# A decoder block on eight cores: the last tile of the down projection in two halves, its norm four chunks at a time, norm sums at another place in the entry, the first shift split

## The chip, the cores and the metric

The kernel runs as one program on the 8 NeuronCores of one Trainium2 chip. Each core computes 2048 tokens of the output with its own copy of the weights and without talking to the others; cores 0 to 3 lie on one die, 4 to 7 on the other. The metric is the device time of the slowest core in microseconds, as the median of several runs. Engines are called by name: TensorE (PE in the profile) multiplies, VectorE (DVE) and ScalarE (ACT) work elementwise, GpSimd (POOL) issues the weight loads, SyncE (SP) the loads and stores of activations.

## The reference, cut to what matters

```python
def rmsnorm(x, g):                       # over the 1024 channels
    y = x * lax.rsqrt(jnp.mean(x * x, axis=-1, keepdims=True) + EPS)
    return y * g

mod = c @ w_ada + b_ada
sh1, sc1, gt1, sh2, sc2, gt2 = split(mod, 6)
h = rmsnorm(x, g_pre_mix) * (1.0 + sc1) + sh1
u_pool, u_x, u_b, u_c, z_a, z_b = split(h @ w_in)            # six times 1024 channels
pg = causal_multiscale_pool(u_pool)      # window means over 2, 4, 8, 16 tokens, less u_pool
y_a = einsum('bsgc,gcd->bsgd', pg, w_pool) * pool_scale
y_b = (u_b * causal_dwconv(u_c * u_x, conv_w, conv_b)) @ w_bout
merged = sigmoid(z_a) * y_a + sigmoid(z_b) * y_b
x = x + gt1 * rmsnorm(merged @ w_o, g_post_mix)
h = rmsnorm(x, g_pre_ffn) * (1.0 + sc2) + sh2
gate, val = split(causal_dwconv(h @ w_up, ffn_conv_w, ffn_conv_b))   # twice 2816 channels
ff = (gelu(gate) * val) @ w_down
x = x + gt2 * rmsnorm(ff, g_post_ffn)
```

Batch 2, 8192 tokens, 1024 channels, feed-forward width 2816, all inputs float32.

## The kernel before, in words

Activations lie with channels on the 128 partitions and tokens along the free axis: 1024 channels are 8 chunks (`NCH`), 2816 are 22 (`NFF`). A core takes its 2048 tokens in two groups (`g` = 0, 1) of 1024 plus 17 tokens of history, and a group in three tiles (`n` = 0, 1, 2) with borders `TB` at 0, 357, 699, 1041; the output leaves out the first 17, so output tiles are 340, 342, 342 wide. Weights stream as bf16 through a ring of 13 slots; GpSimd issues the load of block i when the last matmul group that reads block i-13 is done (`final_group`).

Every engine runs a list written out by hand, strictly in order, and waits on semaphores that count named events. `take` gives each matmul group one of eight PSUM banks in turn, so a group waits until the bank of the group eight before it has been emptied (`FREED`). Sums of squares over channels are matmuls against a matrix of ones (`ones(which, g, n)`: 1 is the norm ahead of the mixer, 2 behind it, 3 ahead of the feed-forward, 4 behind it); `rs` turns them into a reciprocal root by Ln and Exp on ScalarE; `prenorm_x` and `prenorm_h` (VectorE, ScalarE) make h, `postnorm` scales by the root, and then by the gate while adding to x.

Three places matter here.

**The first projections of group 0.** The pool projections (`P`) run on h before its shift is known. Then ScalarE (L714) and VectorE (L1076) write h again with scale and shift, chunks 0 to 3 and 4 to 7 of each tile, VectorE masks the history (`mask`, L921), and the `ZA` projections read it. `u_evac` (L600) brings pool chunks out of PSUM into two buffers `U`, by the parity of the chunk; `window_sums` (L937 to L956) reads them on VectorE. The buffer of chunk 7 is the one that chunk 5 uses. Before, VectorE does the sums of chunk 5, then the shift of the three tiles; ScalarE evacuates chunks 6 and 7 after its shift of each tile.

**The entry of group 1.** While TensorE runs the down projection of group 0 (`down`, L415; 22 matmuls a chunk and tile), SyncE streams x of group 1 through one buffer `XST`, tile by tile (`stream`, L1233); each tile is loaded when VectorE has read the one before. ScalarE squares it (L595), TensorE sums it (`ones(1, 1, n)`), and it is normed. Down goes chunk by chunk up to chunk 3 and then tile by tile (`TAILC` = 4), which lets the norm of a finished tile (`ones(4, 0, n)`, squares at L683 and L1020, `postnorm4` at L985 and L989) run beside the next.

**The end of group 1.** The same list without a next group. Behind the last down matmul stand the last squares, the sum, the root, and the norm of tile 2 in eight chunks. SyncE stores tiles 0 and 1 whole (L1239) and tile 2 by chunks (L1260).

Of the kernel before, what the change touches and what calls it, by code (L numbers as in the profile page):

```python
# [13 lines left out]
NCH = 8  # L14
# [9 lines left out]
NTILE = 3  # L24
NV, NM, NO = NT - XV, NT - XM, NT - XO
# [80 lines left out]

def final_group(tag):
# [13 lines left out]
    return ("dn", g, x[1], NTILE - 1)  # L121


def emit(known):
# [16 lines left out]
    with ExitStack() as es:  # L141
# [31 lines left out]
        def span(n, first):  # L173
            return max(TB[n], first), TB[n + 1]
# [11 lines left out]
        def xs(n, c, first):  # L186
            lo, hi = span(n, first)
            base = NCH * TB[n] + c * (TB[n + 1] - TB[n]) - TB[n]
            return X[:, base + lo:base + hi]
# [139 lines left out]
        def _(e):  # L329
# [88 lines left out]

            e.wait_ge(*INIT.at("ones"))
# [5 lines left out]
            for g in range(NG):  # L425
# [113 lines left out]

                e.wait_ge(*GB.at(g, FS - 1))  # L540
# [7 lines left out]
                for c in range(3, NCH - TAILC):  # L548
                    for n in range(NTILE):
                        down(g, c, n)  # L550
                        if g + 1 < NG and (c, n) == (3, 0):
                            ones(1, g + 1, 0)
                for n in range(NTILE):
                    for c in range(NCH - TAILC, NCH):
                        down(g, c, n)
                        if n == 0 and c == 7 and g + 1 < NG:
                            ones(1, g + 1, 1)
                        if n >= 1 and c == 3 + n:
                            ones(4, g, n - 1)
                        if n == 2 and c == 6 and g + 1 < NG:  # L560
                            ones(1, g + 1, 2)
                if g == NG - 1:
                    ones(4, g, NTILE - 1)

        @block.scalar
        def _(e):
# [110 lines left out]
            def squares4(g, n):  # L677
                if n >= 1:
                    e.wait_ge(*FULL.at("ss", 4, g, n - 1))
                for c in range(NCH):  # L680
                    if c % 4 != 3:
                        e.wait_ge(*of_dn(g, c, n).at("dn", g, c, n))
# [17 lines left out]
            for g in range(NG):  # L700

                if g == 0:
# [8 lines left out]
                    for n in range(NTILE):  # L711
# [120 lines left out]
                more = g + 1 < NG  # L832
                e.wait_ge(*GB.at(g, NFF - 1))
                for c in range(NCH - TAILC):
                    for n in range(NTILE):
                        evac4(g, c, n)
                        if more and (c, n) == (2, 0):
                            squares1(g + 1, 0)
                        if more and (c, n) == (3, 0):
                            rs(1, g + 1, 0, RSA[0])  # L840
                            prenorm_h(1, g + 1, 0, 0, 0)
                for n in range(NTILE):
                    for c in range(NCH - TAILC, NCH):
                        evac4(g, c, n)
                        if more and n == 0 and c == 6:
                            squares1(g + 1, 1)
                        if more and n == 2 and c == 4:
                            squares1(g + 1, 2)
                        if n >= 1 and c == 3 + n:
                            rs(4, g, n - 1, RSB[(n - 1) % 2])  # L850
                        if more and n == 2 and c == 6:
                            rs(1, g + 1, 2, RSA[0])
                    squares4(g, n)
                    if more and n == 0:
                        rs(1, g + 1, 1, RSA[1])
                        prenorm_h(1, g + 1, 1, 0, 0)
                    if more and n == 2:
                        prenorm_h(1, g + 1, 2, 0, 0)
                if not more:
                    e.wait_ge(*XR.at(4, g, 0, NCH - 1))  # L860
                    rs(4, g, NTILE - 1, RSB[0])

        @block.vector
        def _(e):
# [63 lines left out]
            def window_sums(g, c):  # L928
# [4 lines left out]
                for st in range(p + 1):  # L933
# [4 lines left out]
                                    ALU.add).then_inc(*PL.on(g, c, st))  # L938
                    e.wait_ge(*PL.at(g, c, st))
# [75 lines left out]
            def square4(g, n):  # L1015
                if n >= 1:
                    e.wait_ge(*FULL.at("ss", 4, g, n - 1))
                for c in (3, 7):
                    e.wait_ge(*of_dn(g, c, n).at("dn", g, c, n))
# [3 lines left out]
            def postnorm4(g, n, k0=0, k1=NCH + 1):  # L1023
                if k0 == 0:
                    if g == 0 and n == 0:
                        e.wait_ge(*DERS.at(3))
                    for c in range(NCH):
                        e.wait_ge(*of_dn(g, c, n).at("dn", g, c, n))
                for c in range(k0, k1):
                    postnorm(4, g, n, c, lambda k: os4(k, n), RSB[n % 2], 24, XO)  # L1030

            def taps(g, f, v, i):
# [6 lines left out]
                else:  # L1039
                    e.wait_ge(*A1.at(g, f, v, 1))  # L1040
                    e.scalar_tensor_tensor(a[:, :], r[:, 0:NO], prm(C_FW + ch), a[:, :], ALU.mult,  # L1041
                                           ALU.add).then_inc(*A1.on(g, f, v))

# [17 lines left out]
            for g in range(NG):  # L1061

                if g == 0:
# [8 lines left out]
                    window_sums(g, 5)  # L1072
                    for n in range(NTILE):
# [282 lines left out]
```

## Time and profile before

| | |
|---|---|
| median of three runs | 1030.83 us |
| profiled execution, its own time | 1031.4 us |
| its span, core 7, the slowest | 1029.9 us |
| spans of the eight cores | 1021.1 to 1029.9 us |
| TensorE busy | 972.8 us, 94% of the span |
| VectorE busy | 673.1 us, 65% |
| ScalarE busy | 527.5 us, 51% |
| chain that ended last | 88% TensorE, 4% DMA, 3% VectorE, 2% issue |

The span runs from the first to the last instruction of a core; the execution's own time is somewhat longer. TensorE's busy share includes matmuls that follow each other in a pipeline, so what costs time is where it is idle, where the granted clock is low, and what lies before its first and behind its last matmul. The rows below come from the trace of the profiled execution; all times are microseconds from the start of a core's span.

### The profile page before, as it was taken

To read this page: it belongs to the slowest core of one execution; us is meant where nothing else is said; L and a number is where in the kernel's file an instruction comes from. 1 tells how busy PE (TensorE), PEld (TensorE's weight loads), DVE (VectorE), ACT (ScalarE), POOL (GpSimd) and SP (SyncE) were. 2 spreads that over 40 slices of the span, in tenths; PEclk is the share of its full clock that TensorE was granted. 3 is DMA by queue.
4 is the path that set the end of the run, shared out by engine and by line. 5 is a ranking of instruction groups with operands and counts; after the bars stand their busy time and mean duration, and the time that the engine had idled before them with its cause. 6 is when DMAs were issued, how large, how long until landed. Compare 5 with 4: busy or idle time off the path is not lost.

```text
span 1029.9 us, 19582 instructions; the slowest of 8 cores (1021.1 to 1029.9 us)
## 1 busy us (share of the span) xinstructions
PE 972.8 (94%) x6912; PEld 645.9 (63%) x6912; DVE 673.1 (65%) x992; ACT 527.5 (51%) x969; POOL 89.7 (9%) x175
## 2 busy tenths in 40 slices
PE   2689999999999999999899999999999999999993
PEld 1456666666666666666566666666666666666661
DVE  4687354535755998994359775453575599899146
ACT  3453322235587887864445322223557788885131
POOL 3110211100101011001010010000010100000000
PEclk9789999999999999999899999999999999999997
DMA  9998699811764675318589929550186463331225
GB/s 226 170 171 140 96 173 157 131 20 22 110 116 59 110 115 86 57 29 161 128 134 222 221 39 164 87 83 1 22 121 105 70 109 52 56 58 30 43 41 123
DMA packets 29391, 104.44 MB, mean 101 GB/s; under 512 B 3312, under 2 KB 6512, under 8 KB 27760
## 3 DMA queue, kind: packets, MB, share of 16 engines
q0 software_dynamic: 24336, 86.06, 52.6%
q1 hardware_dynamic: 4960, 17.12, 6.5%
q8 instruction: 58, 0.95, 0.4%
q14 instruction: 37, 0.30, 0.1%
HBM read 176.57 MB, written 8.39 MB: 180 GB/s over the span
## 4 chain that ended last, share of the span: by engine, by line
PE 88%; DMA 4%; DVE 3%; issue 2%; ACT 1%; POOL 0%; DVEq 0%; ACTq 0%; SPq 0%; POOLq 0%
PE ps L347 75%; PE ps L415 13%; DMA ring<-w_ada 3%; DMA aS<-xT 1%; DVE aG L937 1%; DVE aT L898 1%; PE ps L355 1%; DVE aS L985 1%; ACT aH L595 0%; ACT L571 0%; DVE aS L974 0%; POOL aX L1216 0%; ACT aH L698 0%; ACT L617 0%; DVE aH L1076 0%
## 5 line engine op out<-in xcount | busy, mean ns | idle before, releaser
L347 PE MATMUL ps<-aH,ring 128*128 128x342 bf16 (+1 forms) x4416 | 660.4, 309 | 8.3 <-ACT aH L698 3.5
L347 PEld LDWEIGHTS ps<-aH,ring 128*128 128x128 bf16 x4416 | 428.6, 97 | 225.8 <-issue 9.0
L415 PE MATMUL ps<-aG,ring 128*128 128x342 bf16 (+1 forms) x1056 | 155.5, 309 | 0.0
L415 PEld LDWEIGHTS ps<-aG,ring 128*128 128x128 bf16 x1056 | 103.3, 98 | 51.1
L347 PE MATMUL ps<-aG,ring 128*128 128x342 bf16 x768 | 119.0, 307 | 2.8 <-ACT aS L617 2.3
L347 PEld LDWEIGHTS ps<-aG,ring 128*128 128x128 bf16 x768 | 74.0, 97 | 41.1 <-issue 4.1
L629 ACT ACTIVATE aS<-ps 128x342 f32<-128x342 f32 x156 | 62.4, 454 | 29.3 <-PE ps L347 29.1
L1107 DVE TENSOR_TENSOR aS<-ps,aS 128x342 f32<-128x342 f32 (+1 forms) x48 | 24.7, 515 | 53.9 <-PE ps L347 53.9
L937 DVE TENSOR_TENSOR aG<-aG 128x1040 f32<-128x1040 f32 (+3 forms) x40 | 49.5, 1237 | 14.1 <-ACT aG L600 11.6
L985 DVE TENSOR_TENSOR aS<-aS,aT 128x342 f32<-128x342 f32 (+1 forms) x96 | 48.2, 510 | 14.6 <-ACT aT L574 14.6
L617 ACT ACTIVATE aS<-ps 128x342 f32<-128x342 f32 x48 | 21.1, 458 | 68.5 <-PE ps L347 65.0
L629 ACT ACTIVATE aG<-ps 128x342 f32<-128x342 f32 x108 | 44.2, 455 | 22.5 <-PE ps L347 22.0
L1013 DVE COPY aS<-ps 128x342 f32<-128x342 f32 (+1 forms) x24 | 12.3, 512 | 66.3 <-PE ps L415 66.3
L753 ACT ACTIVATE aS<-ps 128x342 f32<-128x342 f32 (+1 forms) x48 | 21.9, 457 | 62.4 <-PE ps L347 62.4
L989 DVE SCALAR_TENSOR_TENSOR aX<-aS,der,aX 128x342 f32<-128x342 f32 (+1 forms) x96 | 53.7, 570 | 0.0
L347 PE MATMUL ps<-aH,ones 128*128 128x342 bf16 (+1 forms) x144 | 28.5, 348 | 23.8 <-ACT aH L595 19.2
L758 ACT ACTIVATE aS<-aS,prm_s 128x1026 f32<-128x1026 f32 x16 | 19.9, 1245 | 59.6 <-DVE aS L1107 59.6
L974 DVE TENSOR_TENSOR aS<-ps,aS 128x342 f32<-128x342 f32 x48 | 24.6, 513 | 34.8 <-PE ps L347 29.3
L1212 POOL DMA_DIRECT2D ring<-w_up x44 | 23.2, 528 | 274.4 <-PE ps L347 268.5
L1037 DVE SCALAR_TENSOR_TENSOR aS<-aS,prm_s 128x1024 f32<-128x1024 f32 x36 | 44.6, 1280 | 2.2 <-ACT aS L643 2.2
L1212 POOL DMA_DIRECT2D ring<-w_in x48 | 25.7, 544 | 221.5 <-PE ps L347 115.7
L1041 DVE SCALAR_TENSOR_TENSOR aS<-aS,prm_s 128x1024 f32<-128x1024 f32 x36 | 44.6, 1279 | 0.0
(88 smaller groups left out, 904.3 us busy)
## 6 DMA issues: line engine op xcount, KB each, us to landing
ring<-w_in POOLq DMA_DIRECT2D x48, 512.0 KB, 19.7
ring<-w_up POOLq DMA_DIRECT2D x44, 512.0 KB, 9.0
ring<-w_ada POOLq DMA_DIRECT2D x24, 512.0 KB, 21.6
ring<-w_down POOLq DMA_DIRECT2D x32, 352.0 KB, 5.1
yT<-aX SPq DMA_DIRECT2D x3, 1368.0 KB, 17.4
ring<-w_bout POOLq DMA_DIRECT2D x8, 512.0 KB, 10.8
ring<-w_o POOLq DMA_DIRECT2D x8, 512.0 KB, 7.8
aX<-xT POOLq DMA_DIRECT2D x2, 1368.0 KB, 15.3
```

What stands on the lines that cost most here:

```text
L347: m = e.matmul(ps[:, 0:cols], l, r, start=i == 0, stop=i == len(pairs) - 1)
L415: m = e.matmul(ps[:, 0:wide(n, XO)], wd(g, c, f), gb(f, n), start=f == 0, stop=f == NFF - 1)
L629: e.activation(part(RR[s][v], n, XM), bank("up", g, f, v, n)[:, 0:wide(n, XM)], AF.Copy).then_inc(*RE.on("up", g, f, v, n))
L753: e.activation(part(UX[c % 2], n, XV), bank("ux", g, c, n)[:, 0:wide(n, XV)], AF.Copy).then_inc(*UXE.on("ux", g, c, n))
L937: e.tensor_tensor(dst[:, lo:NT], src[:, lo:NT], src[:, lo - sh:NT - sh], ALU.add).then_inc(*PL.on(g, c, st))
L974: e.tensor_tensor(TMPB[i % 2][:, 0:w], bank("bo", g, n, c)[:, 0:w], SIGB[i % 4][:, 0:w], ALU.mult).then_inc(*BM.on("bo", g, n, c))
L985: e.tensor_tensor(ov(c), ov(c), rst[:, 0:w], ALU.mult).then_inc(*ON.on(which, g, n, c))
L989: e.scalar_tensor_tensor(x, ov(c - 1), der(scol + c - 1), x, ALU.mult, ALU.add).then_inc(*XR.on(which, g, n, c - 1))
L1037: e.scalar_tensor_tensor(a[:, :], r[:, 1:1 + NO], prm(C_FW + 44 + ch), a[:, :], ALU.mult, ALU.add).then_inc(*A1.on(g, f, v, 1))
L1041: e.scalar_tensor_tensor(a[:, :], r[:, 0:NO], prm(C_FW + ch), a[:, :], ALU.mult, ALU.add).then_inc(*A1.on(g, f, v))
L1107: e.tensor_tensor(part(VV[s], n, XV), bank("uc", g, c, n)[:, 0:wide(n, XV)], part(UX[s], n, XV), ALU.mult).then_inc(*VE.on("uc", g, c, n))
L1212: e.dma_start(out=RING[s][:, 0:cols], in_=dr[wname][b]).then_inc(*WL[s].on(tag, by=16))
```

## The change

In the last group the last output tile (342 columns) becomes two of 171 for chunks 3 to 7: tiles 3 and 4 in `LO` and `HI`, in the order `LAST` = 0, 1, 3, 4. Chunks 0 to 2 stay whole (`whole`), eight groups of them being started as before on the first 17 of 22 hidden chunks. `down_last` then runs chunks 3 to 7 tile by tile, so chunk 3 too is now with the tiles, and each tile's sums come after the second chunk of the next. The norms of tiles 3 and 4 gate first (`gate_last`) and multiply by the root afterwards (`norm_last`), each operation over four chunks at once. SyncE stores tile 3 in one piece and tile 4 in two of four chunks.

In the entry of group 1, `ones(1, 1, 1)` goes from behind down chunk 7 of tile 0 to behind chunk 4 of tile 1; ScalarE squares that x tile after down's squares of tile 0; `ones(4, 0, n-1)` comes after chunk 5 for both tiles; VectorE norms x tile 1 ahead of down's tile 0 and does the latter in two parts.

In group 0, VectorE shifts tile 0 and masks ahead of the window sums of chunk 5, and tiles 1 and 2 between their steps. ScalarE evacuates chunk 6 with its shifts and the three tiles of chunk 7 after the first two sigmoids.

```diff
+LO = (0, 357, 699, 699, 870)
+HI = (357, 699, 1041, 870, 1041)
+LAST = (0, 1, 3, 4)
...
+def whole(c, n):
+    return min(n, NTILE - 1) if c < 3 else n
...
+            def down_last(g):
+                early = [(c, n) for c in range(3) for n in range(NTILE)][:8]
+                e.wait_ge(*GB.at(g, FS - 1))
+                for c, n in early:
+                    down(g, c, n, 0, FS)
+                e.wait_ge(*GB.at(g, NFF - 1))
+                for c, n in early:
+                    down(g, c, n, FS, NFF)
+                down(g, 2, 2)
+                for i, n in enumerate(LAST):
+                    for c in range(3, NCH):
+                        down(g, c, n)
+                        if i >= 1 and c == 4:
+                            ones(4, g, LAST[i - 1])
+                ones(4, g, LAST[-1])
...
                     for c in range(NCH - TAILC, NCH):
                         down(g, c, n)
-                        if n == 0 and c == 7 and g + 1 < NG:
+                        if n == 1 and c == 4:
                             ones(1, g + 1, 1)
-                        if n >= 1 and c == 3 + n:
+                        if n >= 1 and c == 5:
                             ones(4, g, n - 1)
...
+            def norms_last(g):                       # ScalarE
+                for c in range(3):
+                    for n in range(NTILE):
+                        evac4(g, c, n)
+                for i, n in enumerate(LAST):
+                    for c in range(3, NCH):
+                        evac4(g, c, n)
+                        if i >= 1 and c == 4:
+                            if i >= 3:
+                                e.wait_ge(*XR.at(4, g, LAST[i - 3], NCH - 1))
+                            rs(4, g, LAST[i - 1], RSB[(i - 1) % 2])
+                    squares4(g, n, LAST[i - 1])
+                e.wait_ge(*XR.at(4, g, 1, NCH - 1))
+                rs(4, g, LAST[-1], RSB[1])
...
                         if n == 0:
                             e.wait_ge(*PGR.at(g, 4))
-                            e.wait_ge(*PGR.at(g, 5))
                         u_evac(g, 6, n)
-                        u_evac(g, 7, n)
                     for p in range(4):
                         for n in range(NTILE):
                             for c in (2 * p, 2 * p + 1):
                                 if c == 0:
                                     e.wait_ge(*HD.at(1, g, NTILE - 1))
                                 sig_a(g, c, n)
+                            if p == 0 and n == 0:
+                                e.wait_ge(*PGR.at(g, 5))
+                                for m in range(NTILE):
+                                    u_evac(g, 7, m)
...
+            def gate_last(g, n):                     # VectorE
+                e.wait_ge(*SQA.at(4, g, n))
+                e.wait_ge(*SQD.at(4, g, n))
+                for c in range(NCH):
+                    e.wait_ge(*of_dn(g, c, whole(c, n)).at("dn", g, c, whole(c, n)))
+                w = HI[n] - LO[n]
+                for k in range(2):
+                    o = four(OF[:, :], k, LO[n] - XO, HI[n] - XO)
+                    gate = DER[:, 24 + 4 * k:28 + 4 * k].rearrange("p (c o) -> p c o", o=1).to_broadcast([128, 4, w])
+                    e.tensor_tensor(o, o, gate, ALU.mult).then_inc(*ON.on(4, g, n, k, "gate"))
+
+            def norm_last(g, n, rst):
+                w = HI[n] - LO[n]
+                root = rst[:, 0:w].rearrange("p (o t) -> p o t", o=1).to_broadcast([128, 4, w])
+                e.wait_ge(*RSY.at(4, g, n))
+                for k in range(2):
+                    o = four(OF[:, :], k, LO[n] - XO, HI[n] - XO)
+                    e.wait_ge(*ON.at(4, g, n, k, "gate"))
+                    e.tensor_tensor(o, o, root, ALU.mult).then_inc(*ON.on(4, g, n, k))
+                for k in range(2):
+                    o = four(OF[:, :], k, LO[n] - XO, HI[n] - XO)
+                    x = four(X[:, NCH * TB[2]:NCH * TB[3]], k, LO[n] - TB[2], HI[n] - TB[2])
+                    e.wait_ge(*ON.at(4, g, n, k))
+                    e.tensor_tensor(x, o, x, ALU.add).then_inc(*XR.on(4, g, n, 4 * k + 3))
+
+            def norms_last(g):
...
+                for i, n in enumerate(LAST):
+                    for c in range(3, NCH):
+                        evac4(g, c, n)
+                        if i == 1 and c == 4:
+                            postnorm4(g, 0)
+                        if i == 2 and c == 4:
+                            postnorm4(g, 1, 0, 5)
+                        if i == 3 and c == 4:
+                            gate_last(g, 3)
+                            norm_last(g, 3, RSB[0])
+                    square4(g, n, LAST[i - 1])
+                    if i == 2:
+                        postnorm4(g, 1, 5, NCH + 1)
+                gate_last(g, 4)
+                norm_last(g, 4, RSB[1])
...
-                    window_sums(g, 5)
-                    for n in range(NTILE):
-                        e.wait_ge(*FULL.at("p", g, NCH - 1, n))
-                        for c in range(4, NCH):
-                            m = e.tensor_scalar(hv(c, n, 0), xrs(n, c), der(c), mod(c), ALU.mult, ALU.add)
-                        m.then_inc(*HD.on(1, g, n))
-                        if n == 0:
-                            mask(1)
+                    shifted(0)
+                    mask(1)
+                    window_sums(g, 5, lambda st: shifted(st + 1) if st < 2 else None)
...
                         if n == 1 and c == 4:
-                            postnorm4(g, 0)
+                            for k in range(NCH):
+                                prenorm_x(1, g + 1, 1, k, RSA[1], 0, 0)
+                        if n == 1 and c == 6:
+                            postnorm4(g, 0, 0, 5)
...
+            y3 = yT[1][:, NCH * lo:NCH * hi].rearrange("p (c t) -> p c t", c=NCH)
+            half = HI[3] - LO[3]
+            e.wait_ge(*XR.at(4, 1, 3, NCH - 1))
+            e.dma_start(out=y3[:, :, 0:half], in_=x3(2, XO)[:, :, 0:half]).then_inc(*ST[2].on(1, "a", by=16))
+            for c in (0, 4):
+                e.wait_ge(*XR.at(4, 1, 4, c + 3))
+                e.dma_start(out=y3[:, c:c + 4, half:],
+                            in_=x3(2, XO)[:, c:c + 4, half:]).then_inc(*ST[2].on(*((1,) if c == 4 else (1, c)), by=16))
```

## Rows read from the trace of the kernel before

**Rows 1.** Waits of TensorE, core 7: total, times, longest.

```profile
PE ps L347 <- ACT aH L595: 19.2, 2, 14.8
```

**Rows 2.** Timeline, first projections, core 7: start, us, engine, line, operation, tiles, count.

```profile
64.33 3.93 DVE L937 TENSOR_TENSOR aG<-aG 128x1040 f32<-128x1040 f32 x3
64.53 2.42 ACT L714 ACTIVATE aH<-aS,mod,der 128x357 bf16<-128x357 f32 x4 [4.09 <-DVE ctf L1071]
...
69.58 0.17 DVE L956 TENSOR_TENSOR aQ<-aS,aG 128x17 bf16<-128x17 f32 x1
69.67 1.58 DVE L1076 TENSOR_SCALAR aH<-aS,der,mod 128x357 bf16<-128x357 f32 x4
...
71.35 0.30 DVE L921 TENSOR_TENSOR aH<-aH,tab_s 128x136 bf16<-128x136 bf16 x1
...
76.61 1.28 ACT L608 ACT_TABLE_LOAD   x1
```

**Rows 3.** Timeline of TensorE alone, there.

```profile
72.01 10.07 PE L347 MATMUL ps<-aH,ring 128*128 128x342 bf16 x48 [3.43 <-DVE aH L921]
```

**Rows 4.** Stretches: busy time and count by engine, clock, DMA share, GB/s.

```profile
72.00:76.00 4.00, 3.99 (x15) 2.10 (x16) 2.60 (x8) 4.00 (x9) 0.00 (x0) 0.50 1.05 178
```

**Rows 5.** Timeline, entry of the second group, core 7.

```profile
499.93 3.14 ACT L595 ACTIVATE aH<-aS 128x342 bf16<-128x342 f32 x8 [3.59 <-DMA aS<-xT]
...
502.98 2.35 ACT L683 ACTIVATE aQ<-aS 128x340 bf16<-128x340 f32 x6
503.32 2.44 PE L347 MATMUL ps<-aH,ones 128*128 128x342 bf16 x8 [4.36 <-ACT aH L595]
505.56 4.61 PE L415 MATMUL ps<-aG,ring 128*128 128x342 bf16 x22
...
509.55 1.90 DVE L898 TENSOR_TENSOR aT<-aS,aT 128x342 f32<-128x342 f32 x4
...
546.80 13.51 PE L347 MATMUL ps<-aH,ring 128*128 128x342 bf16 x91 [1.37 <-ACT aG L600]
```

**Rows 6.** Timeline of TensorE, entry, core 6.

```profile
503.77 2.44 PE L347 MATMUL ps<-aH,ones 128*128 128x342 bf16 x8 [4.82 <-ACT aH L595]
506.01 3.69 PE L415 MATMUL ps<-aG,ring 128*128 128x342 bf16 x22
```

**Rows 7.** Timeline, end of the last group, core 7.

```profile
1004.30 6.54 PE L415 MATMUL ps<-aG,ring 128*128 128x342 bf16 x44
...
1012.55 1.33 PE L347 MATMUL ps<-aQ,ones 128*128 128x342 bf16 x8 [1.72 <-DVE aQ L1020]
...
1014.63 0.49 ACT L574 ACTIVATE aT<-aT 128x342 f32<-128x342 f32 x1
...
1016.35 0.94 DVE L985 TENSOR_TENSOR aS<-aS,aT 128x342 f32<-128x342 f32 x2
...
1022.66 1.06 DVE L989 SCALAR_TENSOR_TENSOR aX<-aS,der,aX 128x342 f32<-128x342 f32 x2
```

**Rows 8.** Tile aS on SyncE: its three loads from issue to landing.

```profile
DMA to landing us min/median/max: 7.0/7.1/12.8
```

**Rows 9.** Stretch with the 64 one-column matmuls, columns as in rows 4.

```profile
59.70:61.30 1.60, 1.60 (x66) 1.58 (x63) 1.41 (x2) 0.46 (x1) 0.88 (x2) 1.00 1.10 177
```

**Rows 10.** Groups of instructions by line and form: busy, mean ns, idle before.

```profile
L937 DVE TENSOR_TENSOR aG<-aG 128x1040 f32<-128x1040 f32 (+3 forms) x40 | 49.5, 1237 | 14.1 <-ACT aG L600 11.6
L985 DVE TENSOR_TENSOR aS<-aS,aT 128x342 f32<-128x342 f32 (+1 forms) x96 | 48.2, 510 | 14.6 <-ACT aT L574 14.6
L355 PEld LDWEIGHTS ps<-ctb,ring 128*128 128x128 bf16 x384 | 12.3, 97 | 6.3 <-issue 4.6
```

**Rows 11.** Stretches of the last stores, columns as in rows 4.

```profile
1021.30:1028.10 6.80, 0.00 (x0) 0.00 (x0) 2.41 (x6) 0.00 (x0) 0.00 (x0) 0.50 1.09 173
1028.10:1029.90 1.80, 0.00 (x0) 0.00 (x0) 0.00 (x0) 0.00 (x0) 0.00 (x0) 0.50 0.02 5
```

More of the change, by code:

```diff
@@ L173, in span @@
         def span(n, first):
-            return max(TB[n], first), TB[n + 1]
+            return max(LO[n], first), HI[n]
         def wide(n, first):
@@ L836, in _ @@
                         evac4(g, c, n)
-                        if more and (c, n) == (2, 0):
+                        if (c, n) == (2, 0):
                             squares1(g + 1, 0)
-                        if more and (c, n) == (3, 0):
+                        if (c, n) == (3, 0):
                             rs(1, g + 1, 0, RSA[0])
@@ L938, in window_sums @@
                                     ALU.add).then_inc(*PL.on(g, c, st))
+                    if between is not None:
+                        between(st)
                     e.wait_ge(*PL.at(g, c, st))
@@ L1027, in postnorm4 @@
                     for c in range(NCH):
-                        e.wait_ge(*of_dn(g, c, n).at("dn", g, c, n))
+                        e.wait_ge(*of_dn(g, c, whole(c, n)).at("dn", g, c, whole(c, n)))
                 for c in range(k0, k1):
-                    postnorm(4, g, n, c, lambda k: os4(k, n), RSB[n % 2], 24, XO)
+                    postnorm(4, g, n, c, lambda k: os4(k, n), RSB[(n if i is None else i) % 2], 24, XO)
             def taps(g, f, v, i):
@@ L1042, in taps, with shifted, four @@
                                            ALU.add).then_inc(*A1.on(g, f, v))
+            def shifted(n):
+                e.wait_ge(*FULL.at("p", 0, NCH - 1, n))
+                for c in range(4, NCH):
+                    m = e.tensor_scalar(hv(c, n, 0), xrs(n, c), der(c), mod(c), ALU.mult, ALU.add)
+                m.then_inc(*HD.on(1, 0, n))
+            def four(a, k, lo, hi):
+                return a.rearrange("p (c t) -> p c t", c=NCH)[:, 4 * k:4 * k + 4, lo:hi]
+            def gate_last(g, n):
+                e.wait_ge(*SQA.at(4, g, n))
+                e.wait_ge(*SQD.at(4, g, n))
+                for c in range(NCH):
+                    e.wait_ge(*of_dn(g, c, whole(c, n)).at("dn", g, c, whole(c, n)))
+                w = HI[n] - LO[n]
[3 more added lines that the diff above has]
+                    e.tensor_tensor(o, o, gate, ALU.mult).then_inc(*ON.on(4, g, n, k, "gate"))
@@ L1182, in _ @@
                         evac4(g, c, n)
-                        if more and (c, n) == (3, 0):
+                        if (c, n) == (3, 0):
                             for k in range(NCH):
@@ L1255, in _ @@
                 store(1, n)
-            lo, hi = span(2, XO)
-            for c in range(NCH):
-                e.wait_ge(*XR.at(4, 1, 2, c))
-                first = NCH * (lo - XO) + c * (hi - lo)
-                e.dma_start(out=yT[1][:, first:first + hi - lo],
-                            in_=xs(2, c, XO)).then_inc(*ST[2].on(*((1,) if c == NCH - 1 else (1, c)), by=16))
+            lo, hi = TB[2] - XO, TB[3] - XO
+            y3 = yT[1][:, NCH * lo:NCH * hi].rearrange("p (c t) -> p c t", c=NCH)
[6 more added lines that the diff above has]
+                            in_=x3(2, XO)[:, c:c + 4, half:]).then_inc(*ST[2].on(*((1,) if c == 4 else (1, c)), by=16))
             for n in range(NTILE):
```

74 lines of the change are left out of this document (38 added, 36 removed).

## The prediction, made before the changed kernel ran

> **What bounds the kernel now.** I read the waits of TensorE first. Core 7, the slowest, has few of them. Two behind L595 hold 19.2 us [rows 1]: 14.8 at the very start, which is not touched, and 4.4 at the entry of the second group. Two more lie where the change reaches: one for the mask, L921, and one for the last squares, L1020; they stand in brackets in the timelines. Everything else in this program is back-to-back matmuls, so a change to ScalarE or VectorE pays only at these places and behind the last matmul.
>
> The timelines of the three places come next. **First projections:**  TensorE's next group waits for the mask. VectorE's three window sums for chunk 5, with their remainder, run from 64.33 to 69.75, its shift of tile 0 comes after them, and the mask ends at 71.65 [rows 2]. TensorE has finished the eight pool chunks at 68.58 and starts again at 72.01, after 3.43 us [rows 3]. After that idle time the granted clock is 0.50, the 1.2 GHz level [rows 4], and 48 matmuls of 342 columns need 9.9 us, where at 2.4 GHz they need 48 x 0.145 = 7.0. So the stop costs 3.4 and 2.9 us more. **Entry:** ScalarE begins the squares of the next x tile at 499.93, when its load has landed, and TensorE has been idle for 4.36 us when it gets their sums at 503.32. There too it goes on slowly: 8 matmuls take 2.24 us instead of 1.16 and 22 take 4.44 instead of 3.19 [rows 5], 2.3 us lost. Core 6, 0.4 us behind core 7 in span, idles 4.82 us and loses 1.08 and 0.33 [rows 6]. **End:** the last matmul of down ends at 1010.84, the sums wait 1.72 us for VectorE's squares, until 1012.55, exp ends at 1015.12, and VectorE, which still has tile 1 in hand, works on tile 2 from 1016.35 to 1023.72; the span ends 6.2 us later, at 1029.9 [rows 7].
>
> **The sum, place by place.** I work in times of the traced run before.
>
> *Shift split, first group.* VectorE shifts tile 0 straight after the ada additions: 64.33 to 65.9 (1.58 for four). The mask needs ScalarE's half too, which ends at 66.95, so it ends at 67.35, and ZA finds tile 0 ready at 68.58: the wait of 3.43 us goes. What is late next is a PSUM bank. TensorE takes eight banks in turn. The first three ZA groups take those of ada 2, ada 3 and chunk 6 tile 0; the fourth takes that of chunk 7 tile 0, and `u_evac(7, 0)` now stands behind all of ScalarE's shifts, the table load, two sigmoids and the wait for chunk 5's window sums. VectorE: mask to 67.35, three sums of 1.25 with two shifts of 1.5 between them and the small gaps, to 74.1, the remainder 1.4 (from rows 2: 69.75 less 64.33 less three pitches of 1.35), so 75.5. ScalarE: three shifts of 2.4 and three evacuations of 0.45 from 64.53 end at 73.0, the table load of 1.28 at 74.3 [rows 2], the sigmoids at 75.1; it evacuates to 76.0. TensorE stops at 68.58 + 3 x 1.16 = 72.1 and goes on at 76.15: an idle time of 4.05 us. The remaining three groups take 3.5 us plus the loss at the low clock; the cases shown are 1.4, 2.3 and 2.9 us. They end between 81.05 and 82.55, against 81.92 before. I take 2.4, so 0.1 later, rounded up to **+0.2 us**; ends -0.9 and +0.7. The wait moves by three groups and does not shrink. VectorE starts the sums of chunk 6 no later than before, so the merges behind it cost nothing; without that cover the next stop would be TensorE's at the bank of the first wp group.
>
> *Sums at the entry.* TensorE puts one whole down group (22 x 0.145 = 3.19 us) before `ones(1, 1, 1)`. It arrives at 502.15. The squares still start with the landing at 499.93: the squares of down's tile 0, now ahead of them on ScalarE, take 2.35 us [rows 5] and fit into the 3.59 us that it idles before that. So the wait is 1.2 us on core 7 and 1.6 on core 6. Waits of that size left the pace alone: after the 1.37 us at 546.80, matmuls run at 0.148 [rows 5]. Gain 3.2 + 2.3 = 5.5 on core 7 and 3.2 + 1.4 = 4.6 on core 6. The slower of the two decides, so I take **-5.0 us**; ends -3.2 (the clock falls all the same) and -5.5. What is queued behind: the prenorm of tile 1 ends on VectorE at 510.4 instead of 511.45 [rows 5], so SyncE's load of tile 2 into the single buffer starts 1 us earlier. It lands 7.1 to 12.8 us later [rows 8], by 517.5 to 523.2; ScalarE wants it at 518.7, and the sums at 526. At the slow end that is a stop of 0.4 us. The two halves of postnorm of down's tile 0 stand on VectorE beside down matmuls; the first store leaves some 1.2 us later, and nobody waits for it before the next group's residual. The ring's weight loads on GpSimd hang on TensorE's progress and come along.
>
> *Last tile in halves.* The 110 matmuls of chunks 3 to 7 of the last tile become 220 of 171 columns. A whole one has a pace of (6.54 - 0.16)/44 = 0.145 us [rows 7], where the 0.16 is the drain of the last one (eight take 1.33 us, 1.16 and the same 0.17): 0.1425 for 342 columns at 2.4 GHz and 0.0025 beside. A half is then 0.0738, +0.28 us in all. Can the weight loads, twice as dense, keep up? 64 one-column matmuls, each with its own 128-column weight load, took 1.6 us, 0.025 us a pair [rows 9], so I take it that they can. The extra ones of tile 3 cost 8 x 0.0738 = 0.6. Last matmul of down: 1010.84 + 0.28 + 0.6 = 1011.7.
>
> VectorE then decides. Counted back from there, tile 1's sums are done at 998.1 and its root at 999.4 (Ln and exp: 1.24). From then on VectorE has no free time: tile 1's postnorm 7.4 (1016.35 to 1023.72 for the same eight chunks [rows 7]), four half evacuations and four half squares at 0.3 each, 2.4, and tile 3's six operations over four chunks. Their size: 342 elements take 510 ns, 1040 take 1237 [rows 10], so 684 take 866, less 0.08 where they follow each other (two in 0.94 instead of 1.02 [rows 7]): 0.79. Six are 4.7. With 0.5 of handovers tile 4's squares are done at 1014.4. TensorE is idle 2.8 us, then 0.25 + 0.76 for the sums, 0.8 for Ln and exp: 1016.2; gating runs beside that. Four operations of 0.79 end at 1019.5, against 1023.72.
>
> Stores: before, data flowed at 173 GB/s until about 1028.1 and hardly any in the last 1.8 us [rows 11]. At that rate the eight chunk stores, 1.4 MB in 1024 pieces of 1368 bytes, take 8.1 us. Now 0.7 MB is left at the end, in two stores with 1024 pieces of 684 bytes. By bytes they take 4.05 us from 1019.6, by pieces 8.1; with the 1.8 us behind the last data the span would end at 1025.5 or 1029.5. No row has such pieces. A piece half as long should cost more than half of a whole one and less than all of it; I put it at 0.65, nearer to bytes since the same queue moves nothing but data there: 5.3 us, 1026.7. Tail: **-3.2 us**; ends -4.4 and -0.4.
>
> Sum against the profiled execution's own 1031.4 us: 1031.4 + 0.2 - 5.0 - 3.2 = 1023.4. The median of the runs is 0.6 lower, so **1022.8 us**.
>
> **A rule that speaks against the halves.** The Trainium skill (TensorE: Matmul & The Clock Gate, Back-to-back issue gap) gives for streams of weight load and matmul a sustained 81 ns at 128 columns and 131 ns at 512; as an estimate between the two, 171 columns would take 87 ns and the halves 2.9 us more, 1025.7 in all. The trace has 145 ns at 342 columns, where the same line would give 109, so it follows another law here.
>
> **Rivals.**
> *The weight load bounds the half matmuls.* A load shows 97 ns of its own [rows 10]; if they queued, 220 x (97 - 74) = 5.1 us: 1027.9. Against it stands the pace of 25 ns [rows 9]; for it, that those had nothing to stream. 0.08. (By the page's line above this would cost 2.9 and not 5.1.)
> *The last stores go by pieces.* A piece of 684 bytes costs what one of 1368 does: tail -0.4 and total 1025.6; with tile 3's half store (1024 such pieces, 8.1 us from 1013.8) still in the queue 2.3 more, 1027.9. 0.17.
> *The entry's wait comes back* at the sums of tile 2, as the load lands late or ScalarE is behind with down's squares: 3 to 5 us of the gain go, 1025.8 to 1027.8. The free time of the buffer speaks against it. 0.10.
> *Slower than before:* a matmul of 171 columns costs nearly what one of 342 does, since each has a fixed cost that streaming hides. Place: the 220 halves; price at the full 0.145: 220 x 0.071 = 15.6 us, total 1038.4. It decides from a pace of 0.110 (8.0/220 above 0.0738). 0.03.
> *No effect at the end:* VectorE's extra work (gating apart from the root, 2.1 us more over both halves) and handovers eat the shorter chain: tail 0, 1026.0. 0.07.
>
> **Numbers.** My forecast, 1019.5 to 1025.5, has 0.55; the remaining cases have the 0.45 above. The range 1018.0 to 1028.0 takes in the forecast with its bounds and the rivals but the slower one; outside I leave the best case of all terms on one side and two rivals at once on the other, under 0.2. Two per cent, about what a measurement of this kernel can tell from no change, is 20.6 us; no case above but a worse form of the slower one reaches that: faster 0.01, same 0.97, slower 0.02.
>
> **What would show it.** No L921 wait at 68.6 us, but one for ACT's L600 at about 72 of 4 us, clock 0.5 behind it. At the entry a wait of 1 to 2 us and a first down group of 3.2 us. Matmuls of 171 columns at 22 in 1.6 us; 3.5 says the slower rival. VectorE without gaps from tile 1's root to tile 4's squares, and the last addition 7 to 8 us after the last matmul of down. The forecast fails if ScalarE frees chunk 7's bank much later than 76, or if the last landing is over 7 us behind the last addition.

## The result, and the profile after

Five runs of the changed kernel have a median of 1023.83 us against 1030.83 us before; the ratio is 0.9931, 95% interval 0.9914 to 0.9948. (Some runs of both kernels, and of those below, were disturbed, with a lower clock on one die or both, and took 1070 us or more; the two medians just given count them, the ratios and every time and difference from here on leave them out.) The forecast was 1022.8 us with a range of 1018.0 to 1028.0: the time lies inside, the change makes 0.7%, within the 2% that was called no change.

The page of the profiled execution; the slowest core is now core 3, and the cores lie closer together.

```profile
span 1022.9 us, 19858 instructions; the slowest of 8 cores (1018.7 to 1022.9 us)
PE 969.9 (95%) x7030; PEld 651.0 (64%) x7030; DVE 675.1 (66%) x992; ACT 528.1 (52%) x980; POOL 89.9 (9%) x175
```

TensorE is busy 2.9 us less in spite of 118 matmuls more; the low clock behind the stop at the entry is gone (below). What it waits for, in total, times and longest:

```profile
PE ps L357 <- ACT aH L622: 17.4, 2, 15.9
PE ps L357 <- ACT aG L627: 5.4, 2, 4.0
PE ps L357 <- DVE aQ L1065: 1.9, 1, 1.9
```

L622 is the old L595, the squares of x; apart from the 15.9 us at the very start it has 1.5 us where it had 4.4 [rows 1, 5]. The mask does not appear any more; in its place stand 4.0 us for L627, the evacuation of the pool chunks. The three places follow.

**First projections**, timeline of core 3 (start, us, engine, line, operation, tiles, count, idle before and its releaser):

```profile
65.53 1.59 DVE L1093 TENSOR_SCALAR aH<-aS,der,mod 128x357 bf16<-128x357 f32 x4
68.31 0.30 DVE L964 TENSOR_TENSOR aH<-aH,tab_s 128x136 bf16<-128x136 bf16 x1 [1.19 <-ACT aH L756]
...
73.99 1.28 ACT L635 ACT_TABLE_LOAD   x1 [0.32 <-DVE aH L1093]
...
76.32 0.17 DVE L1001 TENSOR_TENSOR aQ<-aS,aG 128x17 bf16<-128x17 f32 x1
...
76.64 1.17 ACT L627 ACTIVATE aG<-ps 128x357 f32<-128x357 f32 x3 [0.55 <-DVE aQ L1001]
77.25 6.05 PE L357 MATMUL ps<-aH,ring 128*128 128x342 bf16 x24 [4.00 <-ACT aG L627]
```

Shift and mask come 3 us earlier in the sequence than in [rows 2], and TensorE runs three ZA groups on. Then it stands 4.00 us until chunk 7's bank is empty, which ScalarE does when chunk 5's window sums release the buffer (76.32 plus the handover). It stood 3.43 us in [rows 3].

**Entry**, same core:

```profile
501.53 3.13 ACT L622 ACTIVATE aH<-aS 128x342 bf16<-128x342 f32 x8 [1.65 <-DMA aS<-xT]
...
504.92 1.32 PE L357 MATMUL ps<-aH,ones 128*128 128x342 bf16 x8 [1.48 <-ACT aH L622]
506.08 3.35 PE L425 MATMUL ps<-aG,ring 128*128 128x342 bf16 x22
```

An idle time of 1.48 us, and both the sums (1.32) and the 22 matmuls behind them (3.35) at full pace, where [rows 5] has 4.36, 2.44 and 4.61.

**End**, same core:

```profile
1002.92 5.11 PE L425 MATMUL ps<-aG,ring 128*128 128x171 bf16 x66
...
1009.05 0.57 DVE L1065 TENSOR_TENSOR aQ<-aS 128x171 bf16<-128x171 f32 x2
1009.93 0.77 PE L357 MATMUL ps<-aQ,ones 128*128 128x171 bf16 x8 [1.90 <-DVE aQ L1065]
...
1011.30 0.35 ACT L601 ACTIVATE aT<-aT 128x171 f32<-128x171 f32 x1
1011.87 1.65 DVE L1119 TENSOR_TENSOR aS<-aS,aT 128x684 f32<-128x684 f32 x2
1013.43 1.64 DVE L1124 TENSOR_TENSOR aX<-aS,aX 128x684 f32<-128x684 f32 x2
1014.36 1.16 SPq L1362 DMA_DIRECT2D yT<-aX  x2
```

The last matmul of down ends at 1008.03, the last addition at 1015.07, 7.04 us later, where [rows 7] give 12.88. But the span ends at 1022.9, 7.8 us behind the last addition, against 6.2 on core 7 before. What the stores do in that time (stretches: PE, PEld, DVE, ACT, POOL, then clock, DMA share, GB/s):

```profile
1016.00:1020.00 4.00, 0.00 (x0) 0.00 (x0) 0.00 (x0) 0.00 (x0) 0.00 (x0) 0.50 1.15 120
1020.00:1021.00 1.00, 0.00 (x0) 0.00 (x0) 0.00 (x0) 0.00 (x0) 0.00 (x0) 0.50 0.13 16
```

120 GB/s with all 16 DMA engines full, against 173 in [rows 11]: a piece of 684 bytes takes 16 x 684 / 120 GB/s = 0.091 us of a DMA engine, one of 1368 bytes took 0.127.

**All eight cores, place by place.** From the timelines of each core I read three lengths: the first stage, from the start of the 64 one-column matmuls at some 61 us to that of the next 32 such; the entry, from the sums of x tile 0 to those of x tile 2; the end, in two parts. Means over the cores, in us:

| | first stage | entry | last down matmul to last addition | last addition to end |
|---|---|---|---|---|
| before | 40.3 | 51.8 | 12.88 | 4.7 (2.8 to 6.3) |
| changed | 40.9 | 47.1 | 7.04 | 7.0 (5.6 to 8.2) |

The halves also cost something ahead of the last matmul: from the sums of x tile 2 to the end of down it is 479.35 us before and 480.49 in the changed kernel, 1.1 us more.

### The profile page after: what moved, and what is told of

Its sections match the earlier page's. It is cut to its first block, busy times and chain, and to the rows that moved or that the text cites. A ratio compares the mean times of both kernels' runs of the same rounds, so it can differ in the third digit from the quotient of the medians.

```text
span 1022.9 us, 19858 instructions; the slowest of 8 cores (1018.7 to 1022.9 us)
## 1 busy us (share of the span) xinstructions
PE 969.9 (95%) x7030; PEld 651.0 (64%) x7030; DVE 675.1 (66%) x992; ACT 528.1 (52%) x980; POOL 89.9 (9%) x175
## 4 chain that ended last, share of the span: by engine, by line
PE 88%; DMA 4%; DVE 3%; issue 2%; ACT 2%; POOL 0%; DVEq 0%; ACTq 0%; SPq 0%; POOLq 0%
PE ps L357 76%; PE ps L425 12%; DMA ring<-w_ada 3%; DMA aS<-xT 1%; PE ps L365 1%; DVE aT L941 1%; DVE aS L1030 0%; DVE aG L980 0%; ACT aH L622 0%; ACT L598 0%; DVE aH L1093 0%; DVE aS L1019 0%; POOL aX L1315 0%; ACT aH L740 0%; ACT aT L598 0%
## 5 line engine op out<-in xcount | busy, mean ns | idle before, releaser
L425 PE MATMUL ps<-aG,ring 128*128 128x342 bf16 (+2 forms) x1166 | 154.9, 294 | 0.0
L425 PEld LDWEIGHTS ps<-aG,ring 128*128 128x128 bf16 x1166 | 108.5, 97 | 45.1
L357 PEld LDWEIGHTS ps<-aG,ring 128*128 128x128 bf16 x768 | 74.0, 97 | 41.1 <-issue 4.2
L1030 DVE TENSOR_TENSOR aS<-aS,aT 128x342 f32<-128x342 f32 (+1 forms) x88 | 44.2, 509 | 14.4 <-ACT aT L601 14.1
L1058 DVE COPY aS<-ps 128x342 f32<-128x342 f32 (+2 forms) x26 | 12.3, 477 | 57.2 <-PE ps L425 57.2
L1034 DVE SCALAR_TENSOR_TENSOR aX<-aS,der,aX 128x342 f32<-128x342 f32 (+1 forms) x88 | 49.2, 569 | 0.0
```

The source lines that it names most:

```text
L357: m = e.matmul(ps[:, 0:cols], l, r, start=i == 0, stop=i == len(pairs) - 1)
L425: m = e.matmul(ps[:, 0:wide(n, XO)], wd(g, c, f), gb(f, n), start=f == 0, stop=f == NFF - 1)
L1030: e.tensor_tensor(ov(c), ov(c), rst[:, 0:w], ALU.mult).then_inc(*ON.on(which, g, n, c))
L1034: e.scalar_tensor_tensor(x, ov(c - 1), der(scol + c - 1), x, ALU.mult, ALU.add).then_inc(*XR.on(which, g, n, c - 1))
```

## Taking the change apart

Four kernels ran beside each other on one chip, where the kernel before has 1032.61 us. All differences are small, so I give each time with its ratio to the kernel before and the 95% interval.

**again**: the changed kernel itself.

> The changed kernel once more, on the same chip as the three that undo one part each. Theory: 7 us (0.7%) faster than the kernel before, made of 5 at the entry, 2 to 3 at the end, nothing at the first shift. Rival: the three parts differ from that, and the sum only happens to agree; then one of the three kernels beside this one is more than 1.5 us away from what it is given.

1027.69 us, 0.9953 (0.9941 to 0.9965). The gain is 4.9 us here and 7.0 in the first measurement, so the expected 7 us did not come again. The trace shows where most of the difference is: first stage 40.9, entry 47.2 and 7.04 to the last addition are those of the first profile, but from there to the end it takes 8.4 us on the mean of the cores, not 7.0. On core 6, where it takes 10.0 us, the last stores run at some 100 GB/s where the slowest core of the first profile had 120.

```profile
1016.00:1018.00 2.00, 0.00 (x0) 0.00 (x0) 0.00 (x0) 0.00 (x0) 0.00 (x0) 0.50 1.18 108
1018.00:1020.00 2.00, 0.00 (x0) 0.00 (x0) 0.00 (x0) 0.00 (x0) 0.00 (x0) 0.50 1.15 96
```

**no_shift**: the first shift put back.

```diff
-                    shifted(0)
-                    mask(1)
-                    window_sums(g, 5, lambda st: shifted(st + 1) if st < 2 else None)
+                    window_sums(g, 5)
+                    for n in range(NTILE):
+                        shifted(n)
+                        if n == 0:
+                            mask(1)
```

(and in ScalarE's list `u_evac(g, 7, n)` back behind `u_evac(g, 6, n)`.)

> The changed kernel with the first shift put back: chunk 5's window sums, then the three shifts; chunks 6 and 7 evacuated together. Theory (the wait only moves from the mask to chunk 7's bank): time within 1 us of the changed kernel, and a wait of 3.4 us for the mask in place of one of 4.0 us for the evacuation. Rival (the shift split gains, as the idle time is shorter in sum): 2 to 3 us slower than the changed kernel. Second rival (it costs, 4.0 in place of 3.4 and more of the low clock): 1 to 2 us faster.

1026.07 us, 0.9941 (0.9929 to 0.9954): 1.6 us faster than the changed kernel beside it. The intervals overlap, so the time alone does not tell the first theory (within 1 us) from the second rival (1 to 2 us faster); the wait for the mask is back with 3.4 us.

```profile
PE ps L357 <- DVE aH L962: 3.4, 1, 3.4
```

The first stage takes 40.55 us here and 40.34 before the change; in the seven profiled kernels that have the split and are otherwise alike in this stage it takes 40.9 to 41.5. So the split costs 0.3 to 1.1 us by the traces. It gains nothing in either reading, and the rival that it gains 2 to 3 us is out.

**no_entry**: the sums at the entry put back.

```diff
-                        if n == 1 and c == 4:
+                        if n == 0 and c == 7:
                             ones(1, g + 1, 1)
-                        if n >= 1 and c == 5:
+                        if n >= 1 and c == 3 + n:
                             ones(4, g, n - 1)
```

(with squares, roots and norms on ScalarE and VectorE in their old places.)

> The changed kernel with the entry of the second group put back: the sums of x tile 1 ahead of down's tile 1. Theory: the wait of 4 to 5 us for ScalarE's squares returns and with it 1 to 2 us of low clock, so 4.5 to 5.5 us slower than the changed kernel, some 1028.5. Rival (the entry gained only its idle time, and the end the rest): 3.2 us slower, 1027.

1032.53 us, 0.9998 (0.9989 to 1.0008): 4.8 us slower than the changed kernel, as much as the whole change gains here. On its slowest core, core 2:

```profile
507.07 1.70 PE L357 MATMUL ps<-aH,ones 128*128 128x342 bf16 x8 [4.59 <-ACT aH L622]
508.57 4.70 PE L425 MATMUL ps<-aG,ring 128*128 128x342 bf16 x22
```

The idle time of 4.59 us is back, and the 22 matmuls take 4.53 to the next sums where at full pace they take 3.19. Over the cores the entry takes 53.0 us against 47.2. TensorE idles 4.55 us there on the mean against 0.95, so 3.6 of these 5.8 us are idle time. The rival that only the idle time counts, 3.2 us, is out: the rest is the low clock behind it, which all eight cores show (22 matmuls in 3.56 to 5.20 us, where the changed kernel has 3.35 on each).

**no_tail**: the end put back, in all four engines' lists.

```diff
-                for i, n in enumerate(LAST):
-                    for c in range(3, NCH):
-                        down(g, c, n)
-                        if i >= 1 and c == 4:
-                            ones(4, g, LAST[i - 1])
-                ones(4, g, LAST[-1])
+                for n in range(NTILE):
+                    down(g, 3, n)
+                for n in range(NTILE):
+                    for c in range(4, NCH):
+                        down(g, c, n)
+                        if n >= 1 and c == 3 + n:
+                            ones(4, g, n - 1)
+                ones(4, g, NTILE - 1)
```

> The changed kernel with the end put back: last tile whole, chunk 3 ahead of the tiles, norm in eight chunks, eight stores. Theory: the last addition comes about 4 us later against the last matmul of down, but the last landing 6.2 us behind it instead of 7.8, so 2 to 3 us slower than the changed kernel, 1026 to 1027. Rival (the stores of halves give the whole gain back): within 1 us. Other rival (the stores cost nothing): 4 us slower.

1029.06 us, 0.9964 (0.9951 to 0.9976): 1.4 us slower than the changed kernel, between the theory and the rival that the stores give everything back. These intervals overlap too; the lengths say the same as the time. 12.88 to the last addition again, 5.8 more, of which 1.1 is saved ahead of the last matmul (479.34 us from the sums of x tile 2, against 480.49); and 5.4 us from there to the end against 8.4, 3.1 less. 5.8 - 1.1 - 3.1 = 1.6.

So on this chip: entry 4.8, end 1.4, shift -1.6. The sum of these is 4.6, and the whole measures 4.9. Only the entry's share stands clear of the intervals.

## Is it the stores, the buffer, the order?

The next four kernels ran on another chip, beside the kernel before (1031.96 us) but without the changed kernel. Against that one they are compared by its ratios elsewhere, 0.9931 to 0.9953, and by the lengths in the traces.

**contig**: the last additions write to a buffer in the order of the output, and the output keeps the two halves of that tile one behind the other (they are put together on reading out).

```diff
+        YH = [area(SA, 32768 + 5472 * k, NCH * 171) for k in range(2)]
...
-                    e.tensor_tensor(x, o, x, ALU.add).then_inc(*XR.on(4, g, n, 4 * k + 3))
+                    y = YH[n - 3].rearrange("p (c t) -> p c t", c=NCH)[:, 4 * k:4 * k + 4, :]
+                    e.tensor_tensor(y, o, x, ALU.add).then_inc(*XR.on(4, g, n, 4 * k + 3))
...
-                            in_=x3(2, XO)[:, c:c + 4, half:]).then_inc(...)
+                            in_=YH[1][:, 171 * c:171 * (c + 4)]).then_inc(...)
```

> The changed kernel; the last additions of tiles 3 and 4 write to a buffer of their own, in the order in which the output holds them, so the three last stores move pieces of 5472 and 2736 bytes and not of 684. Same bytes, same instructions on VectorE. Theory (the last stores go by pieces): the end of the span comes 3.5 to 4.5 us behind the last addition, not 7.8, and the kernel is 3 to 4 us faster than the changed one. Rival (they go by bytes, two cores sharing a path): within 1 us of the changed kernel.

1020.43 us, 0.989 (0.9873 to 0.9906), 4.2 to 6.5 us less than the changed kernel by those ratios. Between last matmul and last addition nothing changes, 7.04 us; from there to the end all cores take 2.7 to 3.1 us, less than the 3.5 to 4.5 of the theory. Core 0:

```profile
1015.81 1.11 SPq L1362 DMA_DIRECT2D yT<-aS  x2
1016.80:1018.60 1.80, 0.00 (x0) 0.00 (x0) 0.00 (x0) 0.00 (x0) 0.00 (x0) 0.50 0.91 351
yT<-aS SPq DMA_DIRECT2D x2, 342.0 KB, 2.5
```

(The first line is from the timeline, the second a stretch, the third the issues with their median time to landing.) Same bytes, 351 GB/s instead of 120, landing after 2.5 us instead of 7.0. The rival that bytes on a shared path bound it is out, since the bytes are the same: the short pieces cost the time. The Trainium skill (DMA: Bandwidth & Descriptors, Why small descriptors are slow (HBM only)) names as one reason for slow small ones a fixed overhead of some three cycles per packet. Half the bytes at 0.72 of the time (0.091 of 0.127 us) go the same way. But a fixed cost and a price by the byte are not the whole: by these two figures a piece of 2736 bytes would take 0.20 us, and at 351 GB/s it takes no more than 0.125. What it is in a short piece that costs stays open; `contig` changes its length on both sides of the transfer.

**u7**: chunk 7 of the first group gets a buffer of its own, in a part of the merge buffer that is written later, and ScalarE evacuates it behind each shift.

```diff
+        U7 = area(G, 8208, NT)
...
-                e.activation(part(U[c % 2], n, 0), bank("p", g, c, n)[:, 0:wide(n, 0)],
+                e.activation(part(U7 if (g, c) == (0, 7) else U[c % 2], n, 0), bank("p", g, c, n)[:, 0:wide(n, 0)],
...
                         u_evac(g, 6, n)
+                        u_evac(g, 7, n)
...
-                            if p == 0 and n == 0:
-                                e.wait_ge(*PGR.at(g, 5))
-                                for m in range(NTILE):
-                                    u_evac(g, 7, m)
```

> The changed kernel with a buffer of its own for chunk 7 of the first group, and its evacuation back behind each shift; the order on VectorE is kept. Theory: the wait of 4.0 us for the evacuation goes, but VectorE still sums chunk 6 ahead of the first merges, so TensorE stops some 8 us later at the bank of the first wp group, 3 to 4 us, with the low clock behind it: 0 to 1.5 us faster than the changed kernel. Rival (bank and buffer were all of it, the merges are early enough): 5 to 6 us faster, no stop over 1 us between the pool chunks and the gated projections.

1022.91 us, 0.9916 (0.9901 to 0.9931), 1.5 to 3.8 us less by the ratios. The wait for the evacuation is gone, and another one has come:

```profile
83.44 4.82 PE L358 MATMUL ps<-aH,ring 128*128 128x342 bf16 x32 [2.84 <-DVE aG L1009]
...
92.99 4.82 PE L358 MATMUL ps<-aH,ring 128*128 128x342 bf16 x32 [0.66 <-DVE aG L1009]
```

L1009 is the merge, which empties the banks of the `wp` groups (the products with `w_pool`): TensorE has no bank until VectorE, which sums chunk 6 first, empties one. It is where the theory has it, but 2.84 us, and on seven of the eight cores with no low clock behind (core 7 has 32 matmuls in 4.66 to the next group), so the first stage drops from 40.9 to 38.9 us, more than forecast.

**u7_merge**: the same, with the merges ahead of the window sums.

```diff
-                        if p == 0:
-                            window_sums(g, 6)
-                        if p == 1:
-                            window_sums(g, 7)
+                        if p == 2:
+                            e.wait_ge(*PGR.at(g, 7))
                         merge_a(g, p)
+                        if p == 0:
+                            window_sums(g, 6)
+                        if p == 1:
+                            window_sums(g, 7)
```

> As the kernel with the buffer for chunk 7, and VectorE merges the first chunk pair ahead of the window sums of chunk 6, the second ahead of those of chunk 7. Theory (the merges hold the banks): stops of 2 us at most, no low clock, 4 to 5 us faster than the changed kernel. Rival (VectorE is full over the whole stretch, any order only moves the stop): within 1.5 us of the kernel without the new order.

1019.27 and 1021.09 us, 0.9887 (0.9867 to 0.9907), from two runs only; 4.5 to 6.8 us less than the changed kernel by the ratios. One short wait is left:

```profile
PE ps L358 <- DVE aG L1009: 0.6, 1, 0.6
64.00:84.00 20.00, 20.00 (x139) 13.13 (x137) 17.50 (x37) 13.83 (x28) 2.20 (x4) 1.00 1.04 170
```

20 us without a gap and at full clock, in which VectorE is busy 17.5. The first stage takes 35.0 us on every core, 5.9 less than in the changed kernel and 5.3 less than before. The wait of 0.6 us, though, now stands just behind the 32 one-column matmuls with which I end the stage (at 98.16 on core 1), so 5.3 and 4.7 us are what is really gained. The theory had 4 to 5 against the changed kernel; the rival, that VectorE is full and the stop only moves, is out.

**later**: the sums of x tile 1 one more down group later.

```diff
-                        if n == 1 and c == 4:
+                        if n == 1 and c == 5:
                             ones(1, g + 1, 1)
```

(and root and norm on ScalarE with it.)

> The changed kernel with the sums of x tile 1 one down group later still, behind chunk 5 of tile 1. Theory (what is left of the entry's wait, 0.7 to 1.5 us, is the load's landing alone): the wait goes and up to 1 us with it; the load of tile 2 starts 2 us later and still lands before it is wanted. Rival (the single buffer is now the chain: sums, root, norm, load, squares): the wait comes back at the sums of x tile 2, 1 to 3 us, and the kernel is as fast as the changed one or slower.

1024.74 us, 0.993 (0.9914 to 0.9947), inside or just below the ratios of the changed kernel; no difference from it can be told by the time. In the trace the wait for the squares at the entry is gone (L622 keeps only its 15.7 us at the start), and the entry takes 46.1 us on every core, where the changed kernel has 46.1 to 48.0. No wait comes back at x tile 2.

**Together.** The changed kernel (`anchor`) and two others ran on a third chip, where the kernel before has 1031.49 us.

> The changed kernel once more, beside the two below on the same chip: 0.5 to 0.7% faster than the kernel before. It is what the stores, the buffer and the order are counted against.

1024.81 us, 0.9937 (0.9922 to 0.9953), 8.4 us from last addition to end.

> The changed kernel with the stores in long pieces, the buffer for chunk 7 and the merges ahead of the window sums. Theory (the two lie at opposite ends of the program and add up): 5.9 us at the first projections and 4 to 6 at the end, so 9 to 11 us faster than the changed kernel, ratio to the kernel before 0.983 to 0.986. Rival (the cores run in closer step, and collide more at the last stores or in the loads between): 1 to 4 us less than that.

1015.02 us, 0.984 (0.9824 to 0.9857): 9.8 us faster than the changed kernel beside it and 16.5 faster than the kernel before. By the lengths the first stage gives 6.1 us, less the 0.6 of the wait behind it, and the end 5.4, 10.9 together. The rival of closer step shows itself only a little: where the last stores of `contig` took at most 3.1 us to the end, they now take 2.7 to 3.6.

> The kernel with both, and the sums of x tile 1 one down group later. Theory (from the traces, 47.2 us against 46.1 from the first to the last sums of the entry): 0 to 1 us faster than without it, no wait left for ScalarE's squares. Rival: the difference can't be told from nothing.

1013.26 us, 0.9823 (0.9807 to 0.9838). Faster by 1.8 us than without the last step, more than the theory's 1; the entry takes 46.1 us on every core against 47.4 on the mean, 1.3 less. The intervals overlap, so its share stays open. Its page:

```profile
span 1011.6 us, 19858 instructions; the slowest of 8 cores (1008.7 to 1011.6 us)
PE 967.3 (96%) x7030; PEld 650.1 (64%) x7030; DVE 675.1 (67%) x992; ACT 528.0 (52%) x980; POOL 89.9 (9%) x175
```

## Why the prediction held, step by step

**First shift: right in its mechanism.** The wait left the mask and came up three groups later at chunk 7's bank, forecast at 4.05 us, measured at 4.00. Its cost was mis-sized: forecast at +0.2 with an upper end of +0.7, it is 0.3 to 1.1 by the traces and 1.6 by two times whose intervals overlap. The sum set a loss of 2.9 us to the low clock before against 2.4 after. The 2.9 was that of core 7 alone; the eight cores lose 1.85 us on the mean behind the old stop (48 matmuls against 7.14 us at full clock) and 1.83 behind the new one (24 against 3.65). What is left is the longer stop, 4.00 against 3.44. The sentence that merges behind it "cost nothing" holds for the changed kernel; `u7` shows what that cover was worth, as the bank of the first `wp` group is the next stop once the first is gone.

**Entry: right, in mechanism and size.** -5.0 forecast, -4.8 by `no_entry` and -4.7 by the means of the first two profiles. The remaining wait was put at 1.2 to 1.6 us; seven cores show 0.4 to 1.8, and one has none.

**Halves on TensorE: right, 0.2 us too cheap.** 171 columns were put at 0.0738 us; 66 of them take 5.11 us with the drain, 0.0749 each. With the extra sums that was 0.9 us more ahead of the last matmul, and the traces have 1.1. The rivals on the weight load and on a fixed cost by matmul are out. The straight line between the Trainium skill's two sustained figures (TensorE: Matmul & The Clock Gate, Back-to-back issue gap), an estimate, made it 0.087, which the 0.0749 contradicts; the same section's formula for an isolated matmul, columns over clock plus 2.5 ns, gives 0.0738, within 2% of it.

**VectorE's chain: the term was 0.8 us too long.** Forecast from last matmul to last addition 1019.5 - 1011.7 = 7.8, measured 7.04 on every core. Operations over 684 elements take 1.65 for two, 0.82 and not 0.79, but half evacuations and squares come as pairs of 0.57 and not at 0.3 each with 0.5 of handovers on top. So the idle time of TensorE ahead of the last sums is 1.90, not 2.8.

**Stores: the step that was mis-sized.** I put -3.2 on the end. The value measured on the second chip is -1.4, and the first two profiles give -2.4 on the mean of the cores (-5.8 + 1.1 + 2.3). I had taken core 7's 6.2 us behind the last addition as the state before and allowed 7.1 after, 0.9 more. Yet core 7 was at the slow end of eight cores between 2.8 and 6.3, and after the change it is 7.0 on the mean in one session and 8.4 in two others. The cost of a piece was put at 0.65 of a long one and is 0.72 in the first profile, with 0.107 us (102 GB/s) 0.84 on core 6 of `again`. Tile 3's half store was not in the way: ahead of the last two the queue is empty. Wrong was to draw the state before from one core, here as in the loss at the first shift. What contig shows in its place: with long pieces this whole term is 2.8 us.

That the total came out within 1.0 us of 1023.83 is partly luck: the chain was put 0.8 us too long, while the stores, the shift and the halves were put too cheap. `again`, 4.9 us faster than before where 8.0 was forecast, shows how far it can be off on another chip.

## What to carry to other kernels

Behind the last matmul, count the contiguous pieces of the last store and not only its bytes: halving a tile took 5.8 us off the chain behind the last matmul and made each piece half as long, and the stores took 2.3 to 3.1 of it back, until the last addition wrote in the order of the output. When a wait is removed on an engine that takes buffers in turn, follow the turn to the next one that is not free, here a buffer, then a bank that waits for the merges. The first step alone lost 0.3 to 1.1 us in this stage; with the buffer it is 1.4 us shorter than in the kernel before, with buffer and order of the merges 4.7. Whether buffer and order would give as much without the first step was not run. And an idle time that a few groups of independent work can cover is worth more than its length if the clock falls behind it.

## What the runs showed of the hardware

Idle times of nearly the same length are not always followed by the low clock. In the changed kernel core 3 stands 4.00 us and then needs 6.05 us for 24 matmuls of 342 columns:

```profile
77.30:80.00 2.70, 2.70 (x10) 1.40 (x11) 2.49 (x3) 1.06 (x4) 0.00 (x0) 0.50 1.05 164
```

Its granted clock is 0.50 there, the 1.2 GHz level. Core 0 stands as long:

```profile
76.46 3.65 PE L357 MATMUL ps<-aH,ring 128*128 128x342 bf16 x24 [4.01 <-ACT aG L627]
76.46:80.00 3.54, 3.54 (x25) 2.37 (x26) 3.23 (x4) 1.81 (x5) 0.00 (x0) 1.00 1.05 170
```

24 matmuls in 3.65 us, granted clock 1.00, the 2.4 GHz level. Of the eight cores of `again` two (39.0 us for the first stage) pay nothing behind that stop and four over 2.5 us (41.5 to 41.8). Over all profiled kernels with this stop its cost is its length plus 0 to 2.9 us (stages of 39.0 to 42.0 us), and in each of them the slowest core pays. Length alone does not decide: behind the 3.44 us stop all eight cores of the kernel before lose 1.4 to 2.9 us and seven of `no_shift` as much, and behind the 2.84 us in `u7` core 7 lost nothing, core 1 lost 1.3 us:

```profile
84.70 6.13 PE L358 MATMUL ps<-aH,ring 128*128 128x342 bf16 x32 [2.84 <-DVE aG L1009]
```
